# Loading the weight stream in pairs of units, 1 MB at a time

**Profile.** One profiled execution on the slowest core, in us unless ns is written; L12 is line 12 of the kernel. 1 busy time (PEld: TensorE's weight loads), 2 busy tenths in 40 slices (PEclk: granted clock), 3 DMA queues, 4 the chain that ended last, 5 costly groups with the idle time before them and its releaser, 6 DMA issues.

```text
span 1657.1 us, 26947 instructions
## 1 busy us (share of the span) xinstructions
PE 1540.6 (93%) x9360; PEld 1505.7 (91%) x9360; DVE 1281.3 (77%) x2590; ACT 649.2 (39%) x838; POOL 831.5 (50%) x497
## 2 busy tenths in 40 slices
PE   6995188999999998999999998999999999999996
PEld 6995088999899998999999998999999999999996
DVE  7999998468899998678777741377777777777775
ACT  5332053333333333566665642433333333333332
POOL 5797043333666765666666676234444443344301
PEclk9998589999999999999999999999999999999998
DMA  4221021222766776799999999588998999999851
GB/s 172 90 76 51 0 80 39 90 76 86 245 224 224 267 246 217 284 361 368 359 359 361 348 386 392 184 313 328 344 341 328 356 336 327 329 343 342 327 187 54
DMA packets 149502, 407.59 MB, mean 246 GB/s; under 512 B 12224, under 2 KB 75968, under 8 KB 147648
## 3 DMA queue, kind: packets, MB, share of 16 engines
q1 hardware_dynamic: 89776, 215.27, 38.0%
q0 software_dynamic: 36864, 134.23, 21.6%
q10 hardware_dynamic: 22800, 57.42, 8.9%
HBM read 349.99 MB, written 56.89 MB: 246 GB/s over the span
## 4 chain that ended last, share of the span: by engine, by line
PE 74%; DMA 5%; DVE 1%; ACT 1%; POOL 0%; issue 0%; DVEq 0%; ACTq 0%
PE ps_unit L752 30%; PE ps_unit L812 18%; PE ps_misc L812 17%; PE ps_unit L568 5%; DMA acts_dram<-act_ring 3%; PE ps_misc L786 2%; DMA raw<-stream 1%; PE ps_misc L712 1%; ACT gates L1063 1%; DMA rows<-u_rows,expert 0%; DVE y_all L1623 0%; POOL w_lo L447 0%; ACT act_ring L1035 0%; PE ps_unit L699 0%; DVE gate L1448 0%
## 5 line engine op out<-in xcount | busy, mean ns | idle before, releaser
L447 POOL TENSOR_TENSOR w_lo<-raw,w_hi 128x1024 fp32r<-128x1024 f32 x172 | 423.9, 2469 | 349.2 <-ACT w_hi L867 238.6
L752 PE MATMUL ps_unit<-mov_hi,w_hi 128*128 128x416 f32 x1024 | 366.0, 357 | 8.5 <-POOL w_lo L447 8.5
L532 POOL DMA_INDIRECT rows<-v_rows,expert x128 | 207.1, 1618 | 318.4 <-DVE sums L1357 309.5
L752 PE MATMUL ps_unit<-mov_hi,w_lo 128*128 128x416 f32 x1024 | 362.8, 354 | 0.0
L752 PE MATMUL ps_unit<-mov_lo,w_hi 128*128 128x416 f32 x1024 | 359.7, 351 | 0.0
L867 ACT ACTIVATE w_hi<-raw 128x1024 fp32r<-128x1024 f32 x300 | 315.7, 1053 | 86.4 <-ACT act_ring L1035 60.4
L1087 ACT ACTIVATE prod_hi<-prod 128x416 fp32r<-128x416 f32 x128 | 70.7, 552 | 368.7 <-PE ps_misc L812 367.4
L1543 DVE TENSOR_TENSOR prod_lo<-prod,prod_hi 128x416 fp32r<-128x416 f32 x128 | 75.7, 592 | 171.2 <-ACT prod_hi L1087 171.1
L752 PEld LDWEIGHTS ps_unit<-mov_hi,w_hi 128*128 128x128 f32 x1024 | 193.8, 189 | 10.8 <-ACT w_hi L867 5.3
L752 PEld LDWEIGHTS ps_unit<-mov_lo,w_hi 128*128 128x128 f32 x1024 | 194.2, 190 | 2.8
L752 PEld LDWEIGHTS ps_unit<-mov_hi,w_lo 128*128 128x128 f32 x1024 | 193.5, 189 | 1.5
(11 more groups left out here) (214 smaller groups left out, 2820.0 us busy)
## 6 DMA issues: line engine op xcount, KB each, us to landing
raw<-stream SPq DMA_DIRECT2D x300, 512.0 KB, 4.7
acts_dram<-act_ring ACTq DMA_DIRECT2D x128, 208.0 KB, 5.5
gates_dram<-gates ACTq DMA_DIRECT2D x13, 2048.0 KB, 10.6
gates_in<-gates_dram SPq DMA_DIRECT2D x16, 1664.0 KB, 14.5
acts_in<-acts_dram SPq DMA_DIRECT2D x32, 832.0 KB, 7.3
hid<-x_t SPq DMA_DIRECT2D x4, 544.0 KB, 6.9
rows<-u_rows,expert POOLq DMA_INDIRECT x128, 6.8
rows<-v_rows,expert POOLq DMA_INDIRECT x128, 7.7
```

Source lines behind the costliest of these rows:

```text
L447: nc.gpsimd.tensor_tensor(w_lo[:, j, :], raw[:, j, :], w_hi[:, j, :].bitcast(F32), ALU.subtract).then_inc(lo_made, 1)
L532: nc.gpsimd.indirect_dma_start(out=rows[:, n % ROWS_RING, :], out_offset=None, in_=table, in_offset=bass.IndirectOffsetOnAxis(ap=expert[:, ...
L752: last = nc.tensor.matmul(dense_psum(j), w[:, j, k * P:(k + 1) * P], m[:, k, 0:DENSE], start=(k == 0 and n == 0), stop=(k == KC - 1 and n ...
```

**Starting point.**

- median of 3 runs: 1658.46 us
- the profiled execution: 1659.93 us
- its span: 1657.1 us
- TensorE busy: 1540.6 us (93%)
- VectorE busy: 1281.3 us (77%)
- GpSimd busy: 831.5 us (50%)
- ScalarE busy: 649.2 us (39%)
- moved by DMA: 407.59 MB, mean 246 GB/s
- loads of the stream: 300 of 512.0 KB, median 4.7 us to landing

**Task.**

```
proj = rmsnorm(x) @ w_in                      # 1024 -> 2560
y    = concat(rms(gated conv A), rms(conv B)) # causal depthwise convolutions, 3 and 31 taps
h    = x + y @ w_out
q    = rmsnorm(h) @ w_q                       # 8 heads x 2 x 128
s    = q . sub_keys                           # 128 keys on each side
top 16 of each side -> top 16 of 16 x 16 pairs -> expert e, gate = softmax(top scores)
act  = gelu(rmsnorm(h) . u_experts[e])        # 16384 experts
out  = rmsnorm(h + sum(gate * act * v_experts[e])) * final_norm_g
```

**Patch.** The stream is laid out in pairs, so that a partition's data of two units lie together (8 KB). A load brings both units of a pair into two neighbouring slots, with one semaphore for each half of the ring. It is issued once the second unit of the pair that was there has been split. What reads `raw` is otherwise as before.

```diff
-        raw_in = [sem(f"raw_in{s}") for s in range(RING)]
+        raw_in = [sem(f"raw_in{s}") for s in range(RING // 2)]
...
-            def load(lap, j, by_dve=False):
+            def load(lap, pair, by_dve=False):
 
                 if not (isinstance(lap, int) and lap == 0):
-                    wait_split(sp, lap - 1, j, by_dve)
-                src = stream[bass.ds(RING * lap + j, 1)].rearrange("a p n -> p (a n)")
-                sp.dma_start(raw[:, j, :], src).then_inc(raw_in[j], 16)
+                    wait_split(sp, lap - 1, 2 * pair + 1, by_dve)
+                src = stream[bass.ds(RING // 2 * lap + pair, 1)].rearrange("a p n -> p (a n)")
+                sp.dma_start(raw[:, 2 * pair:2 * pair + 2, :].rearrange("p j n -> p (j n)"), src).then_inc(raw_in[pair], 16)
...
-            for j in range(1, RING):
-                load(0, j)
+            load(0, 1)
             first_load = FIRST_V // RING - U_AFTER + 2
             with sp.Fori(1, first_load) as lap:
-                for j in range(RING):
-                    load(lap, j)
+                for pair in range(RING // 2):
+                    load(lap, pair)
...
-                    for j in range(RING):
-                        load(FIRST_V // RING + 2 * group + q + 2, j, True)
+                    for pair in range(RING // 2):
+                        load(FIRST_V // RING + 2 * group + q + 2, pair, True)
...
-                pool.wait_ge(raw_in[j], 16 * (lap + 1))
+                pool.wait_ge(raw_in[j // 2], 16 * (lap + 1))
...
-                act.wait_ge(raw_in[j], 16 * (lap + 1))
+                act.wait_ge(raw_in[j // 2], 16 * (lap + 1))
...
+    stream = stream.reshape(N_UNITS // 2, 2, P, KC * P).transpose(0, 2, 1, 3).reshape(N_UNITS // 2, P, 2 * KC * P)
```

More of the change, by code:

```diff
@@ L400, in _ @@
                 load_gates(s, s)
-                for j in range(RING):
-                    load(first_load + s, j)
+                for pair in range(RING // 2):
+                    load(first_load + s, pair)
                 load_acts(s, s)
@@ L406, in _ @@
             for lap in range(first_load + 2, FIRST_V // RING + 2):
-                for j in range(RING):
-                    load(lap, j, lap > LOW_LAP)
+                for pair in range(RING // 2):
+                    load(lap, pair, lap > LOW_LAP)
             def value_group(pair_lap, s, gates_too=True):
@@ L1487, in split_low @@
                 lap, j = u // RING, u % RING
-                dve.wait_ge(raw_in[j], 16 * (lap + 1))
+                dve.wait_ge(raw_in[j // 2], 16 * (lap + 1))
                 dve.wait_ge(hi_made, u + 1)
```

**Forecast.** TensorE was taken to bound the kernel where most of the stream is read, transfers close behind. 1658.5 + 1.5 (opening) + 1.5 (load at 999 us) - 2 (idle time) gave about 1660 us, 8 times in 10 between 1651 and 1676.

**Outcome.** Run time went up by 0.74%.

The change took 1673.19 us (median of 13 runs, 1667.76 to 1680.68) beside 1661.85 us for the kernel before (median of 13 runs, 1654.60 to 1667.42 but for one of 6023.74): a ratio of 1.0074, interval 1.0060 to 1.0089, so about 12 us slower. The profiled execution of the change took 1680.68 us, the longest of its 13; stage differences read from its trace (20.1 us over the span) are therefore larger than those of the median run.

What follows compares the result with a forecast made beforehand.

Steps and rivals of the forecast that it cites:

- the opening: Start of the kernel: 512 KB more stand ahead of the activations, estimated at +1.5 us.
- the load at 999 us: Load on the chain of waits for 21.06 us, before a 2.36 us split: its pair lands about 1.5 us later.
- 2 given back in the gate stage: Late gate stage: longer runs may occupy the transfer engines less, winning 2 us of TensorE's 7.8 us idle time.
- The value stage: TensorE busy throughout, 1064 matmuls in 200 us; loads have roughly 14 us of slack, so little delay reaches the path.
- the 5 us a lap that I had expected: ScalarE waits some 5 us for loads in each lap that also fetches gates; little of it reaches the path.
- The strongest way to be slower: Gate laps eat the splits' lead; TensorE waits 2 us in some 13 laps, about 1687 us; over 1% slower: 0.13.

**Why the prediction was right in its range and wrong in its sum.**

The prediction was 1660 us (1651 to 1676), most likely within 1%. The time was 1673.19 us, 1.0074 of before, so the call and the range held, the range by 3 us. That is the width of the range and not the sum: 1.5 us for the opening, 1.5 for the load at 999 us, less 2 given back in the gate stage, made +1 us where about 12 were measured.

**The main cause is where the stream lies in DRAM: two units of a partition together, so that the rows of two partitions are 8 KB apart and not 4.** With the layout by units put back, and transfers of 1 MB, refills by pairs and the first load all as in the change, the kernel took 1.0023 of before (interval 1.0001 to 1.0044) instead of 1.0074 (1.0060 to 1.0089). That is 0.5% of the time, 8 to 9 us. TensorE's idle time in the gate stage (660 to 980 us of each trace) was 6.7 us before, 14.2 with the change and 6.0 with the layout put back; the change's trace is of its longest run, and three other kernels with the layout in pairs had 11.0, 11.4 and 15.8 us. Nor is it the packet of 8 KB: the layout in pairs read in packets of 4 KB took 1.0087, though there the slots in SBUF also stood 32 bytes apart. And with the layout by units, transfers of 1 MB and packets of 4 KB, the step between partitions in DRAM alone, 8 KB instead of 4, took the time from 1.0023 to 1.0149.

The later refill by itself is not the cause: with every load one unit later up to the gate stage's end, the kernel took 0.9982. Asking for two units at once is not quite cleared. With the kernel before's loads of 512 KB refilled in pairs it took 1.0029 (1.0004 to 1.0055), and TensorE was idle for 12.9 us in the gate stage; with the layout by units and loads of 1 MB, refilled in pairs, and the first load as before, it took 1.0012 (1.0000 to 1.0025).

The way to TensorE is shown by the waits. The results of the u units are written to DRAM (spilled), and ScalarE waits for an older spill before it reads the next gates out of PSUM. It did so 22 times and 40.7 us in the gate stage, where it was 13 times and 25.1 us; TensorE waits for ScalarE, and the unit behind a wait of 5.9 us ran at a granted clock of 0.78. The longest waits are for the first spill behind a gate write of 2 MB on the same queue. Its median time to landing was 8.7 us before and after, its longest 10.8 and then 13.8 us. The spill's own packets took no longer (median 69 ns in the gate stage in both traces), and the change's packets of 8 KB took 364 ns in the mean, as long as two of 4 KB before (182 ns each). So the longer time is not in these packets, and how the place of the reads in DRAM brings it about is open. I had taken steps of exactly 8 KB to be the harm, but with 512 bytes more behind each 8 KB of a partition the kernel took 1.0067, as the change. So the place matters, and not by the rule I had for it. The Trainium skill has on its page DMA: Bandwidth & Descriptors (Latency and other measured facts) that copies slow down at row steps of large powers of two in HBM, measured from 512 KiB up, that at 4 MiB a padding of 4 KiB restored the rate and 192 bytes did not, and it calls its account of the mechanism an inference. No run here used a step that large or a padding of 4 KiB; that a step in DRAM alone can cost time, the 1.0149 agrees with.

**The opening: right that it costs, mis-sized, and by another way.** I counted 512 KB more ahead of the activations as +1.5 us. With the first load put back the change gained 3 us (1.0055 instead of 1.0074), and 2 us with the layout by units (1.0012 instead of 1.0023); the intervals overlap in both, and the traces put it at 2.2 to 3.8 us by the 384th matmul. The activations themselves were hardly late: ScalarE began on them 0.17 us later. But GpSimd's first split of a unit moved from 5.89 us to 7.30 us, and so over the start of VectorE's `mov_lo` (the small parts of the activations): its first one took 1.85 us instead of 0.78, and at the end one more of the eight fell beside a split, at some 2.9 us each. All eight took 15.56 us instead of 12.40, and 12.62 with the first load put back. The Trainium skill says on its page SBUF — State Buffer (Who interferes with whom) that a VectorE instruction with two inputs in SBUF contends with a GpSimd instruction that reads SBUF. The trace agrees: `mov_lo` has two such inputs, and the split reads two.

**The load at 999 us: the size nearly right, by another way.** The load that TensorE waits for at the end of the u units was to land 1.5 us later, and TensorE to wait that much longer. It landed sooner after its issue (16.45 us instead of 21.06), since it was issued later (at TensorE's 6004th matmul instead of the 5973rd), and TensorE's wait for the split behind it grew by 1.2 us, from 5.0 to 6.2.

**The gate stage: the step that failed.** "Longer runs may occupy the transfer engines a little less; of the idle time above I give back 2 us." The first half was right: the loads occupied the engines for 602 us instead of 630. The second does not follow from it. TensorE's idle time there did not wait for the sum of the traffic. The largest part of its growth, from 6.7 to 12.3 us, was for ScalarE's reading of the gates, which waited for the landing of a spill of 208 KB behind a gate write of 2 MB, and the sum had no term for that wait. From the 3500th to the 6300th matmul, which takes in the gate stage and the last u units, the trace lost 15.6 us, the load at 999 us included, where the sum had 1.5 lost and 2 won; TensorE's idle time in it grew from 17.5 to 27.4 us.

**The value stage: right.** ScalarE waits for the loads more often (12 times and 17.3 us, where it was 4 times and 3.7), by less than the 5 us a lap that I had expected, and its lead of about three units takes it all: 1064 matmuls in 200 us before and after. The strongest way to be slower, TensorE losing 2 us in each of 13 laps with gates, did not come about (its terms add up to 1686 us and not to the 1687 that I wrote).

**What to carry to other kernels.**

A layout in DRAM is a change of its own: undo it alone, with the same transfers, before blaming the size or the timing of the transfers. Where the transfer engines are nearly full, ask which single transfer an engine waits for, and read its landing times; a lower share of busy time for another queue says nothing about it. And when the first load of a kernel grows, look at which engines then work at the same time, not only at when the bytes arrive.

**What was not expected of the hardware.**

- The same 1 MB, in packets of 4 KB, took 1.0023 or 1.0149 of the time before by the step between partitions in DRAM alone, 4 or 8 KB. With pairs together in DRAM, and 32 bytes between the slots in SBUF, it took 1.0087.
- Runs of 2 KB did not help: the kernel took 1.0148, and TensorE, which ran through the value stage without a pause before and after the change, waited there for 8.5 us.
- The spill's packets of 1664 bytes took 69 ns in the median of the gate stage in every run, whatever the packets of the loads (2, 4 or 8 KB). What grew was the longest time from a spill's issue to its landing.
- `mov_lo`, 0.78 us by itself, took some 2.9 us beside a split on GpSimd.
- Refilling each slot one unit later was not slower: 0.9982, interval 0.9962 to 1.0002.
